# Sixteen conditioning column groups summed over k by GpSimd, with their sums over partitions in pairs

**Profiler page.** How to read it: one execution, slowest core, us unless ns; L and a number is a source line. 1 busy time by engine, 2 the same in 40 slices (tenths; PEclk the granted TensorE clock), 3 DMA queues, 4 the chain that set the end, 5 groups by cost and what they waited for, 6 DMA issues and landing times.

```text
span 590.9 us, 15105 instructions; the slowest of 8 cores (580.0 to 590.9 us)
## 1 busy us (share of the span) xinstructions
PE 515.6 (87%) x6728; PEld 362.1 (61%) x6728; DVE 284.5 (48%) x630; ACT 179.5 (30%) x317; POOL 45.4 (8%) x30
## 2 busy tenths in 40 slices
PE   0766999899989999999789978998977897999995
PEld 0534876676756676767566756676434554776763
DVE  0647377564464355436443842695734312344431
ACT  4345224213431243234223401435623121211110
POOL 0001340140030003000300002000100000000000
PEclk9965999899999999999889978999979997999997
DMA  8999562425426833872267238028489999999920
GB/s 216 260 280 300 137 169 71 143 72 148 141 73 167 240 96 89 272 217 73 72 215 215 93 62 276 1 59 198 182 269 299 297 282 286 289 292 329 338 105 18
DMA packets 101606, 108.44 MB, mean 184 GB/s; under 512 B 11020, under 2 KB 86310, under 8 KB 101543
## 3 DMA queue, kind: packets, MB, share of 16 engines
q1 hardware_dynamic: 100823, 105.26, 60.6%
q10 hardware_dynamic: 720, 2.23, 1.4%
HBM read 107.22 MB, written 0.26 MB: 182 GB/s over the span
## 4 chain that ended last, share of the span: by engine, by line
PE 73%; DVE 12%; SPq 4%; ACT 4%; DMA 4%; issue 3%; DVEq 0%; ACTq 0%
PE bank L575 18%; PE bank L645 8%; PE bank L599 7%; PE bank L600 5%; PE bank L601 5%; PE bank L608 5%; PE bank L583 3%; SPq L468 3%; DMA wring<-in_ada_w 3%; PE bank L789 2%; PE bank L826 2%; PE bank L805 2%; PE bank L999 1%; PE bank L1019 1%; PE bank L878 1%
## 5 line engine op out<-in xcount | busy, mean ns | idle before, releaser
L599 PE MATMUL bank<-hhi,whi 128*128 128x512 f32 (+1 forms) x152 | 66.1, 435 | 7.4 <-DVE wlo L1525 4.9
L549 POOL TENSOR_TENSOR wlo<-wring,whi 128x1024 fp32r<-128x1024 f32 (+1 forms) x18 | 41.5, 2314 | 317.0 <-ACT whi L1127 317.0
L600 PE MATMUL bank<-hlo,whi 128*128 128x512 f32 (+1 forms) x152 | 61.7, 406 | 0.0
L601 PE MATMUL bank<-hhi,wlo 128*128 128x512 f32 (+1 forms) x152 | 61.4, 404 | 0.0
L575 PE MATMUL bank<-arena,late 128*64 128x256 f32 x464 | 55.2, 391 | 1.2 <-issue 1.2
L575 PEld LDWEIGHTS bank<-arena,late 128*64 128x64 f32 x464 | 32.9, 140 | 19.2 <-issue 4.9
L608 PE MATMUL bank<-hwin,wring 128*128 128x128 f32 (+1 forms) x240 | 38.3, 317 | 2.8 <-ACT arena L1160 2.2
L608 PEld LDWEIGHTS bank<-hwin,wring 128*128 128x128 f32 x240 | 34.0, 221 | 7.8 <-ACT arena L1160 2.5
L599 PEld LDWEIGHTS bank<-hhi,whi 128*128 128x128 f32 (+1 forms) x152 | 29.2, 192 | 14.3 <-DVE wlo L1525 5.0
L1127 ACT ACTIVATE whi<-wring 128x1024 fp32r<-128x1024 f32 (+1 forms) x19 | 19.1, 1030 | 52.0 <-PE bank L601 31.3
L601 PEld LDWEIGHTS bank<-hhi,wlo 128*128 128x128 f32 (+1 forms) x152 | 29.5, 194 | 7.3
(11 more groups left out here) (349 smaller groups left out, 895.0 us busy)
## 6 DMA issues: line engine op xcount, KB each, us to landing
wring<-in_w_in SPq DMA_DIRECT2D x20, 1024.0 KB, 10.8
wring<-in_ada_w SPq DMA_DIRECT2D x19, 1024.0 KB, 7.5
arena<-in_ffn_w_up SPq DMA_DIRECT2D x36, 512.0 KB, 10.2
wring<-in_w_in SPq DMA_DIRECT2D x16, 512.0 KB, 5.1
arena<-in_ffn_w_down SPq DMA_DIRECT2D x7, 1024.0 KB, 17.2
arena<-in_ada_w SPq DMA_DIRECT2D x5, 1024.0 KB, 15.5
arena<-in_w_out SPq DMA_DIRECT2D x4, 1024.0 KB, 13.7
wring<-in_ffn_w_up SPq DMA_DIRECT2D x8, 512.0 KB, 10.2
```

The costliest lines, as they stand in the source:

```text
L549: pool.tensor_tensor(split_part(wlo, u, i), by_k(g)[:, :, m0:m1], split_part(whi, u, i).bitcast(F32), ALU.subtract).then_inc(sem("w_lo"), 1)
L599: pe.matmul(o, hi[:, k, :], hhi[:, k, :], start=k == 0, stop=False)
L600: pe.matmul(o, hi[:, k, :], hlo[:, k, :], start=False, stop=False)
L601: q = pe.matmul(o, lo[:, k, :], hhi[:, k, :], start=False, stop=k == depth - 1)
```

**Timings so far.**

| what | us |
| --- | --- |
| time before, median of 3 runs | 598.08 (597.51 to 623.93) |
| the profiled execution's own time | 592.89 |
| its span, slowest core (cores 580.0 to 590.9) | 590.9 |
| PE busy in the span | 515.6 (87%) |
| DVE busy | 284.5 (48%) |
| ACT busy | 179.5 (30%) |
| POOL busy | 45.4 (8%) |
| chain that ended last: PE | 73% |
| chain that ended last: DVE | 12% |

**Computes.**

```python
cond = jax.nn.silu(c)                                   # 1024 numbers
mod = (cond @ ada_w[l] + ada_b[l]).reshape(B, 6, D_MODEL)   # ada_w: 1024 x 6144, f32
sh1, sc1, g1, sh2, sc2, g2 = [mod[:, j] for j in range(6)]
h = _modulate(x, sh1, sc1)
x = x + g1[:, None, :] * _hybrid_mixer(h, ...)          # RWKV-7, HGRN2 and attention branches
h = _modulate(x, sh2, sc2)
x = x + g2[:, None, :] * _conv_glu_ffn(h, ...)
```

**Patch.** The sixteen "ada" steps leave TensorE's list. GpSimd takes them in their ring slots: it multiplies a slot's 2048 elements per partition by silu(c), and adds halves three times (1024, 512 and 256 elements), the last into one of now four rows of sums. That releases the slot. The "mod" steps take two groups each, so there are eight in place of sixteen. The list of fill has 26 steps to a tile in place of 32, and the number taken at each of the 20 points is set anew.

```diff
-    def one_ada():
-        g = ada_group()
-        tiles.append(("ada", g, g, (0, 256)))
-        pending.append(g)
+    def two_ada():
+        pending.append(ada_group())
+        ada_group()
...
         g = group("in", [(hg(1, h), 0, P), (hg(2, h), P, P)], KD, 256)
         tiles.append(("f", h, g, (0, P)))
         one_mod()
-        one_ada()
+        two_ada()
         gate((5, 4, 2, 3)[h])
         tiles.append(("i", h, g, (P, 2 * P)))
-        one_mod()
-        one_ada()
         g = group("in", [(hg(0, h), 0, P), (hg(3, h), P, P)], KD, 256)
         tiles.append(("q", h, g, (0, P)))
         one_mod()
-        one_ada()
+        two_ada()
         tiles.append(("o", h, g, (P, 2 * P)))
-        one_mod()
-        one_ada()
...
+        for g, n in ada_no.items():
+            if n >= len(MOD_ORDER):
+                release[g] = ("mod_row_copied", n + 1)
...
-        POINTS = ([3, 2] + [2, 2] * 2 + [2, 1] * 3 + [2, 2, 1] + [1] * 5) * RW_TILES
+        POINTS = ([2, 2] + [2, 1] * 4 + [1] * 10) * RW_TILES
...
+            def weighted_rows(g):
+
+                n, w = ada_no[g], by_k(g)
+                row = SUMS[:, n % 4, :]
+                pool.wait_ge(sem(landed[g][0]), landed[g][1])
+                if n == len(MOD_ORDER):
+                    pool.wait_ge(sem("small_set"), 2)
+                    pool.wait_ge(sem("mod_col"), len(MOD_ORDER))
+                if n >= len(MOD_ORDER) + 4:
+                    pool.wait_ge(sem("tile_ready"), tile_at["mod", g_of_ada[n // 2 * 2 - 4]] + 1)
+                link(pool.tensor_tensor(w, w, condw[:, :, 0:1].broadcast_to([P, KD, 256]), ALU.mult))
+                for half in (4, 2):
+                    link(pool.tensor_tensor(w[:, 0:half, :], w[:, 0:half, :], w[:, half:2 * half, :], ALU.add))
+                q = pool.tensor_tensor(row, w[:, 0, :], w[:, 1, :], ALU.add)
+                q.then_inc(sem("mod_row_copied"), 1)
+
             for g in range(G_UP):
+                if ada_no.get(g, 0) >= len(MOD_ORDER):
+                    weighted_rows(g)
                 for i in (i for i in units if tiles[i][2] == g):
...
-                elif kind == "ada":
-                    q = row_sums(g, o)
                 elif kind == "mod":
-                    pe.wait_ge(*freed(tile_at["ada", g]))
-                    row = sums[:, ada_no[g] % 2, :]
-                    if 12 <= ada_no[g] < 20:
-                        for m in range(2):
-                            q = pe.matmul(o[:, m:m + 1], row[:, P * m:P * (m + 1)], ones[:, 0:1], start=True, stop=True)
+                    n = ada_no[g]
+                    pe.wait_ge(sem("mod_row_copied"), n + 2)
+                    pair = [(e, m, SUMS[:, (n + e) % 4, P * m:P * (m + 1)]) for e in range(2) for m in range(2)]
+                    if 12 <= n < 20:
+                        for e, m, row in pair:
+                            q = pe.matmul(o[:, 2 * e + m:2 * e + m + 1], row, ones[:, 0:1], start=True, stop=True)
...
+                        for e in range(2):
+                            pe.matmul(o[OWN * e:OWN * (e + 1), 0:OWN_COLS], ones[:, 0:OWN], SUMS[:, (n + e) % 4, :],
+                                      start=True, stop=True)
...
-                if kind == "ada":
-                    act.activation(sums[:, ada_no[arg] % 2, :], b[:, 0:256], ACT.Copy).then_inc(sem(f"bank_free{i % 2}"), 1)
-                    return
```

More of the change, by code:

```diff
@@ L271, in trunk @@
         sums = flat(outs[:, 8:12, :]).rearrange("p (n d) -> p n d", n=2)
+        SUMS = flat(outs[:, 4:12, :]).rearrange("p (n d) -> p n d", n=4)
         VALID, VROW = GATES[:, 5, :], arena[0:1, 24, :]
@@ L397, in trunk @@
         for i, (kind, arg, g, cols) in enumerate(tiles):
-            last_tile[g] = i if kind != "mod" else last_tile[g]
+            last_tile[g] = i
             if kind in ("gate", "out", "up"):
@@ L423, in trunk @@
         tile_at = {(t[0], t[1]): i for i, t in enumerate(tiles)}
-        STEP = {"f": 1, "i": 1, "ckv": 1, "kr": 1, "gate": 2, "proj": 2, "q": 4, "o": 4, "cq": 4, "ada": 8, "mod": 1}
+        STEP = {"f": 1, "i": 1, "ckv": 1, "kr": 1, "gate": 2, "proj": 2, "q": 4, "o": 4, "cq": 4, "mod": 1}
         DEPTH = {"proj": 4, "mod": 1}
@@ L538, in _, with link @@
         def _(pool):
+            chained = [0]
+            def link(ins):
+                chained[0] += 1
+                ins.then_inc(sem("pool_chain"), 1)
+                pool.wait_ge(sem("pool_chain"), chained[0])
+            def weighted_rows(g):
[12 more added lines that the diff above has]
+                q.then_inc(sem("mod_row_copied"), 1)
+            g_of_ada = {n: g for g, n in ada_no.items()}
             for g in range(G_UP):
+                if ada_no.get(g, 0) >= len(MOD_ORDER):
+                    weighted_rows(g)
                 for i in (i for i in units if tiles[i][2] == g):
@@ L608, in products @@
                         q = pe.matmul(o[:, 0:HALO + W - t0], by_k(g)[:, k, m0:m1], hwin[:, k, t0:], start=k == 0, stop=k == depth - 1)
-                elif kind == "ada":
-                    q = row_sums(g, o)
                 elif kind == "mod":
-                    pe.wait_ge(*freed(tile_at["ada", g]))
-                    row = sums[:, ada_no[g] % 2, :]
-                    if 12 <= ada_no[g] < 20:
-                        for m in range(2):
-                            q = pe.matmul(o[:, m:m + 1], row[:, P * m:P * (m + 1)], ones[:, 0:1], start=True, stop=True)
-                    else:
[L618 to L623, removed]
+                    n = ada_no[g]
[4 more added lines that the diff above has]
+                            q = pe.matmul(o[:, 2 * e + m:2 * e + m + 1], row, ones[:, 0:1], start=True, stop=True)
+                    else:
+                        for e in range(2):
+                            pe.matmul(o[OWN * e:OWN * (e + 1), 0:OWN_COLS], ones[:, 0:OWN], SUMS[:, (n + e) % 4, :],
+                                      start=True, stop=True)
+                        for e, m, row in pair:
+                            x = 2 * e + m
+                            q = pe.matmul(o[STRIP * x:STRIP * (x + 1), OWN_COLS:COLS], ones[:, 0:STRIP], row, start=True, stop=True)
                 else:
@@ L648, in products @@
                             q.then_inc(sem("first_half"), 1)
-                if kind == "ada" or k1 == depth:
+                if k1 == depth:
                     q.then_inc(sem("tile_ready"), 1)
@@ L1454, in read_out @@
                     if 12 <= n < 20:
-                        q = dve.tensor_tensor(mod[:, 2 * n:2 * n + 2], b[:, 0:2], vec[:, 2 * n:2 * n + 2], add)
+                        q = dve.tensor_tensor(mod[:, 2 * n:2 * n + 4], b[:, 0:4], vec[:, 2 * n:2 * n + 4], add)
                     else:
                         dve.wait_ge(sem("ld_gate_bias"), 192)
-                        part = slice(OWN * (n % 2), OWN * (n % 2) + OWN)
-                        dst = (G1 if n < 12 else G2)[part, n % 4 // 2, :]
-                        q = dve.tensor_tensor(dst, b[part, 0:COLS], dst, add)
+                        dst = (G1 if n < 12 else G2)[:, n % 4 // 2, :]
+                        q = dve.tensor_tensor(dst, b[:, 0:COLS], dst, add)
                     q.then_inc(sem(f"bank_free{i % 2}"), 1)
```

**Outcome.** Slower: a run takes 8.1% more time than it did.

| | before | after |
| --- | --- | --- |
| median of the runs, us | 597.80 (4 runs) | 645.20 (643.39 to 648.18, 4 runs) |
| ratio after to before | 1 | 1.0807, 95% interval 1.0760 to 1.0854 |
| span of the profiled execution, slowest core, us | 590.9 | 644.6 |
| PE busy, us | 515.6 | 523.4 |
| DVE busy, us | 284.5 | 348.8 |

A forecast was written before the change was run, and what follows sets the result against it. TensorE was taken to set the pace for most of each tile. Removing 16 us of ada steps and 4 us of mod steps, about a quarter bringing nothing, was to leave 11 to 14 us: 586 us, range 577 to 599.

The forecast's parts named there:

- This should stay off the path: GpSimd's sums, 8.7 us a group, 35 us a tile, are wanted many steps after their loads; roughly 6 us to spare.
- the rate used: GpSimd's cost for the sums: 2314 ns for 1024 elements per partition, with 3840 elements a group.
- GpSimd runs slower while VectorE works, or the in-place sums hold the four slots so long: Strongest way to the other side: low parts and loads come late; 5 us lost per tile gives about 606 us.
- That leaves 11 to 14 us: Net gain in the recurrence from TensorE's shorter list of fill, out of 20 us removed.
- a quarter off 20 us: About a quarter of TensorE's saving brings nothing: VectorE's results end the wait there, or less fill remains for gaps.
- The merged "mod" step: Sixteen mod steps of TensorE's fill become eight, each taking little more than a single one (0.58 us); saves another 4 us.

**Why the prediction was wrong.**

The forecast was 586 us, down from 598; measured were 645.2 us. The main cause of the 47 us lost: while a GpSimd instruction with two SBUF operands runs, VectorE's products and sums of two SBUF operands, and its scalings and copies within SBUF, wait for its end. With the change VectorE was busy 348.8 us in place of 284.5, and the kernel took 645.2 us. With the same list for TensorE, and the slots held by empty instructions in place of GpSimd's arithmetic (6.8 us a group in place of 9.0), it took 598.5 us. Two VectorE instructions of 0.69 us took 3.65 and 3.59 us and ended 0.55 and 0.54 us behind GpSimd's, while those that read PSUM kept their 0.28 us on average. The Trainium skill, on the page GPSIMD Engine Reference, section Key points, says that GpSimd shares its SBUF interfaces with VectorE, with contention for VectorE's instructions that have two SBUF inputs or run in a 2-port performance mode. The trace agrees: products of two SBUF operands rose from 691 to 1980 ns on average, and a one-input instruction on SBUF from 427 to 1556 ns (in which mode the latter ran no run shows).

Point by point:

- "This should stay off the path", of GpSimd's sums: this is the step that failed. GpSimd was costed by its own time and by when its results are wanted, and both came out: 8.7 us a group were forecast and measured, and TensorE was not seen to wait for a sum. (The first is in part luck: by the rate used the weighting would take 4.6 us and the additions 4.1; measured were 3.8 and 5.0.) What was not costed is what GpSimd does to VectorE while it works. The trace of before shows it already, at two of the four tile ends. VectorE's copy of 128x64 took 1.98 us where it began in GpSimd's low part, and 0.13 us at the end of the tile before, where the low parts began only at 230.32 us (timelines of before, GpSimd, then VectorE):

```profile
281.47 4.65 POOL L549 TENSOR_TENSOR wlo<-wring,whi 128x1024 fp32r<-128x1024 f32 x2 [46.48 <-ACT whi L1127]
```

```profile
229.45 0.13 DVE L1758 COPY arena<-arena 128x64 f32<-128x64 f32 x1
...
281.89 1.98 DVE L1758 COPY arena<-arena 128x64 f32<-128x64 f32 x1
```

- "GpSimd runs slower while VectorE works, or the in-place sums hold the four slots so long", the way named to the other side, at 606 us: the sign was right, but the mechanism the other way round for the first and absent for the second. GpSimd lost little (its last addition took 0.92 us, and 0.74 where it did almost nothing else), and VectorE was the one that slowed. Holding the slots for 6.8 us a group with nothing else done cost nothing (ratio 1.0000, 0.9962 to 1.0038), and in the change TensorE never waited for a low part or a load in the recurrence; it did, for 24.7 us in all, where GpSimd's work was cut into pieces and so took longer.
- "That leaves 11 to 14 us", TensorE's saving: also wrong. (The sum does not come out either: a quarter off 20 us leaves 15.) With TensorE's list of the change and almost nothing on GpSimd the kernel took 599.4 us, ratio 1.0010. With the list of before and the conditioning steps shortened by 7.6 us it took 599.1 us, ratio 1.0039. That time was on the chain of waits as the chain is drawn, because a full engine's instruction before is always a link; it was not on it in the sense that its removal shortened the kernel in these two runs. What TensorE gave up with the shortened steps it got back as idle time, 7.5 us more by the two traces: 3.5 for VectorE, 1.9 for ScalarE, 2.1 for nothing that the profile shows. The merged "mod" step, the sums over partitions of two groups at once, was underrated for half of them: for the gates its row products took 0.58 us as for a single group (with only the last addition on GpSimd), as assumed, but for the shift and scale columns, products with 128x128 weights, the step took 0.98 us against 0.50.
- A second price was not seen ahead: the clock. Where TensorE stood idle its granted clock fell, to 0.77, 0.94 and 0.80 in three stretches of 30 us in the middle of the recurrence (1.00 and 0.91 in the first two before), and eight products that take 1.09 us where it had not stood idle took 2.00. TensorE is busy 7.8 us longer than before with fewer products, and 13.3 us longer (523.4 against 510.1) than with the same products and only the last addition on GpSimd; the lower clock is the only reason that the traces show.

What stays open: with almost nothing on GpSimd, its low parts collided with one VectorE product at a tile's end in three tiles (2.66 in place of 0.69 us), and TensorE's clock fell behind it. The kernel before has two such collisions, with the copy shown above (1.98 and 1.64 in place of 0.13 us). How much of the missing saving that is, and how much would not have come in any case, was not separated; moving the low parts by one step in the list did not move them in time. Also, adding GpSimd's load alone to the kernel before cost 23.9 us and not 47. Its instructions are shorter, and the longer list of fill may cover more of the waits; the two were not told apart.

**What to carry to other kernels.**

GpSimd is not a free engine beside VectorE: before work with two SBUF operands is moved there, list the VectorE instructions on SBUF operands that will run at the same time and ask whether they are on the path. Where it must be, short instructions limit each wait, at the price of GpSimd's time. And a piece on the chain of waits of a full engine is worth its length only if the wait behind it moves too: shorten the piece in a run before a schedule is built on it.

**What the runs showed of the hardware.**

- VectorE waits out the whole of a GpSimd instruction: a stretch of 256 elements on GpSimd (0.7 to 0.8 us each) left VectorE at 297.7 us busy, one of 2048 and 1024 (3.8 and 2.6 us) at 348.8 us, although GpSimd worked longer in the first (220.7 against 187.1 us). In the trace of the change, all 62 VectorE instructions that read SBUF alone (reciprocals and fills aside) and began while a two-operand instruction of GpSimd ran ended behind it; in the kernel before all 9, with GpSimd's work in pieces all 71.
- GpSimd waits for VectorE in the same way: of its sixteen weightings in the change nine took 3.61 to 3.63 us, five 4.07 to 4.09 us, which began while VectorE ran an instruction with two SBUF operands, and two 3.80 us, which began in one of its scalings within SBUF.
- VectorE's instructions with a PSUM operand were not slowed: 40 of them took 284 ns before and 282 ns after on average. Nor was the reciprocal, though it works in SBUF alone: 949 ns in both. Even a copy of 128x8 in SBUF, 0.17 us alone, had a mean of 963 ns.
- GpSimd's multiplication of 2048 elements by a broadcast column took 3784 ns, while its additions of 1024, 512 and 256 took 2554, 1476 and 920 ns, waits for VectorE included; the last took 744 ns where GpSimd did almost nothing else.
